# Output products of two blocks: seven products of sums for two token tiles, with merged values kept in DRAM

**Trace summary.** One profiled execution on the slowest core, in us unless ns is written; L12 is line 12 of the kernel. 1 busy time (PEld: TensorE's weight loads), 2 busy tenths in 40 slices (PEclk: granted clock), 3 DMA queues, 4 the chain that ended last, 5 costly groups with the idle time before them and its releaser, 6 DMA issues. The chain is left out here.

```text
span 3233.7 us, 43574 instructions
## 1 busy us (share of the span) xinstructions
PE 3030.6 (94%) x15436; PEld 2461.9 (76%) x15436; DVE 2020.8 (62%) x3934; ACT 1678.4 (52%) x2700; POOL 1123.7 (35%) x848
## 2 busy tenths in 40 slices
PE   7995999989997899998999979997999999989998
PEld 7994888767885567775778858876887778878787
DVE  7774889989998556555541156667654766443432
ACT  4544679855994667774111033335776577631121
POOL 3451012200221556662222233325555654532232
PEclk9997999999998899999999989998999999999999
DMA  5666433353333631105652245435444544455522
GB/s 172 204 193 199 135 106 89 103 180 112 93 94 126 220 119 48 42 24 165 171 146 102 98 150 151 149 122 194 146 139 146 191 150 127 140 169 154 150 92 91
DMA packets 426561, 436.47 MB, mean 135 GB/s; under 512 B 30976, under 2 KB 320128, under 8 KB 426240
## 3 DMA queue, kind: packets, MB, share of 16 engines
q1 hardware_dynamic: 422672, 426.65, 42.6%
q10 hardware_dynamic: 3696, 7.34, 0.6%
HBM read 277.42 MB, written 156.50 MB: 134 GB/s over the span
## 5 line engine op out<-in xcount | busy, mean ns | idle before, releaser
L1444 PE MATMUL p_pr<-p_hT,p_w_hi 128*128 128x512 f32 x896 | 354.2, 395 | 14.4 <-POOL p_w_lo L1197 9.6
L1445 PE MATMUL p_pr<-p_hT,p_w_hi 128*128 128x512 f32 x896 | 351.9, 393 | 0.0
L1446 PE MATMUL p_pr<-p_hT,p_w_lo 128*128 128x512 f32 x896 | 351.5, 392 | 0.0
L2980 PE MATMUL p_pr<-t2h_high,p_w_hi 128*128 128x512 f32 x784 | 316.0, 403 | 24.0 <-POOL p_w_lo L2729 10.8
L1725 POOL TENSOR_TENSOR a_prob<-a_prob,a_inv 128x1024 f32<-128x1024 f32 (+12 forms) x104 | 250.7, 2419 | 210.1 <-DVE a_inv L1770 209.9
L1197 POOL TENSOR_TENSOR p_w_lo<-p_w_raw,p_w_hi 128x256 fp32r<-128x256 f32 x144 | 107.4, 778 | 601.7 <-DVE p_level L1334 390.9
L2981 PE MATMUL p_pr<-t2h_low,p_w_hi 128*128 128x512 f32 x784 | 308.1, 393 | 0.0
L2982 PE MATMUL p_pr<-t2h_high,p_w_lo 128*128 128x512 f32 x784 | 307.0, 392 | 0.0
L1237 ACT ACTIVATE p_relu<-p_isc,p_level 128x2048 int8<-128x2048 f32 (+5 forms) x192 | 276.9, 1444 | 22.1 <-DVE p_level L1334 17.4
L900 PE MATMUL t_pj_ps<-t_w_hi,t_hT_slot 128*128 128x356 f32 (+2 forms) x768 | 271.6, 354 | 11.7 <-DVE t_w_lo L734 5.5
L1745 DVE CUSTOM_DVE_ANT_0 a_prob<-a_s_ps,a1n_mask 128x512 f32<-128x512 f32 (+3 forms) x320 | 189.4, 608 | 141.5 <-PE a_s_ps L1879 136.9
(11 more groups left out here) (298 smaller groups left out, 7286.0 us busy)
## 6 DMA issues: line engine op xcount, KB each, us to landing
o_gates<-s_gT SPq DMA_DIRECT2D x64, 512.0 KB, 4.9
p_w_raw<-in_w_in SPq DMA_DIRECT2D x56, 512.0 KB, 4.4
t2n_w_raw<-in_w_in SPq DMA_DIRECT2D x56, 512.0 KB, 4.9
s_hT<-t_hT_slot SPq DMA_DIRECT2D x16, 1024.0 KB, 6.4
s_qT<-t_qT_slot SPq DMA_DIRECT2D x32, 512.0 KB, 5.1
p_hT<-s_hT SPq DMA_DIRECT2D x32, 512.0 KB, 9.8
s_gT<-p_o_sb SPq DMA_DIRECT2D x64, 256.0 KB, 4.8
s_gT<-keep_tables SPq DMA_DIRECT2D x64, 256.0 KB, 4.6
```

The source lines that it names most:

```text
L1444: nc.tensor.matmul(pr[n % NPR][:], wh, hi, start=(k == 0), stop=False)
L1445: nc.tensor.matmul(pr[n % NPR][:], wh, lo, start=False, stop=False)
L1446: last = nc.tensor.matmul(pr[n % NPR][:], wl, hi, start=False, stop=(k == KD - 1))
L2980: nc.tensor.matmul(pr[bank][:], wh, hi, start=opens and k == 0, stop=False, skip_group_check=True)
```

**Starting point.**

| what | before |
|---|---|
| median of 3 runs | 3233.43 us (3232.52 to 3235.37) |
| profiled execution, its own time | 3235.39 us |
| span of the profiled execution | 3233.7 us |
| PE busy | 3030.6 us, 94% |
| DVE busy | 2020.8 us, 62% |
| ACT busy | 1678.4 us, 52% |
| POOL busy | 1123.7 us, 35% |
| mean granted TensorE clock | 0.968 of full speed |
| output products | 3 lines x 512 instructions, the first at 1690.0 us, the last ends with the second block |

**Computes.**

```python
# first block
y = g[:, :, 0] * (a @ w_branch_a[layer]) + g[:, :, 1] * (b @ w_branch_b[layer])
x = x + y @ w_out[layer]
# second block
merged = gate_a * (y_a @ w_proj_a[l]) + gate_b * (y_b @ w_proj_b[l])
y = merged @ w_out[l]
x = x + gate * _rms(y, g_post[l])
```

**Patch.** In the output stage two token tiles form a pair. The 2 x 2 blocks of inputs (tile by half of the inputs) and the 2 x 2 blocks of `w_out` (half of the inputs by half of the columns) are combined into sums, and seven products of 128 x 512 by 512 give the four quarters of the pair's result, where there were eight. The quarters are put together from three PSUM banks by copies (`keep`) and additions (`add`). The seven sums of inputs are formed and split for each pair; the seven blocks of weights once for each block. The merged values no longer stay on chip: each unit stores its slice to a DRAM buffer (`c.yT`), and each pair loads its four blocks from there. `w_out` comes in four blocks, loaded one unit ahead of the last group. One buffer of `x_in` is kept where there were two. The merge weights change their layout only. Of the diff, the core:

```diff
+def product_order(pairs):
+
+    P1, P5, P6, P2, P7, P3, P4 = range(7)
+    sequence = []
+    for p in range(pairs):
+        sequence += [(p, P1)] + ([(p - 1, P4)] if p else []) + [(p, x) for x in (P5, P6, P2, P3, P7)]
+    sequence.append((pairs - 1, P4))
+    return sequence, {product: q for q, product in enumerate(sequence)}
...
+    LATE = range(KD, RING)
+    y_raw = [pieces((in_raw, LATE), (y_raw_more, range(3))), pieces((in_raw, range(2, KD)), (beside, (KD - 1,)))]
+    y_lo = [pieces((in_lo, LATE), (y_lo_more, range(3))), pieces((in_lo, range(2, KD)), (in_hi, (KD - 1,)))]
+    y_hi = [pieces((in_hi, LATE), (y_hi_more, range(3))), pieces((in_hi, range(KD - 1)))]
...
+    def x_out(p, i):
+        if p % 2 == 0:
+            return gates[:, i].rearrange("p b n -> p (b n)")
+        return (in_raw[:, 0:2] if i else y_out[:]).rearrange("p b n -> p (b n)")
+
+    def quarter(p, x):
+        j = x % 2
+        return x_out(p, x // 2)[:, j * BANK:(j + 1) * BANK]
+
+    def banks(p):
+        n = 3 * (p % 2)
+        return [b_ps[m // 2][:, m % 2] for m in (n, n + 1, n + 2)]
+
+    def start(p):
+        return 7 * p - 1
+
+    def finish_at(n):
+        p, i = divmod(n, 2)
+        return AT[p, P4 if i else P3] + (3 if second else 1 if i else 2)
...
+            def load_wo():
+
+                if not second:
+                    sp.wait_ge(mixed, GROUPS * KB)
+                for n, r in enumerate((r11, r12, r22, r21)):
+                    k, j = (0, 0, 1, 1)[n], (0, 1, 1, 0)[n]
+                    sp.dma_start(r[:], wo[0, k * KB * P:(k + 1) * KB * P, j * BANK:(j + 1) * BANK].rearrange("(k p) n -> p k n", p=P)
+                                 ).then_inc(wo_loaded[n], 16)
+
+            def store_y(u):
+                tg, dc = divmod(u, KD)
+                sp.wait_ge(summed, u + 1)
+                sp.dma_start(c.yT[dc, :, tg * BANK:(tg + 1) * BANK], y_out[:, u % 2]).then_inc(y_stored[u % 2], 16)
+
+            def load_y(p):
+                s = p % 2
+                for b, k0, i in ((Y11, 0, 0), (S1, 0, 1), (Y22, KB, 1), (Y12, KB, 0)):
+                    t0 = (2 * p + i) * P
+                    sp.dma_start(y_raw[s][b], c.yT[k0:k0 + KB, :, t0:t0 + P].rearrange("k p t -> p k t")).then_inc(y_loaded[s], 16)
+
+            def load_x(n):
+                sp.dma_start(x_in, x_dram[rows(n), :]).then_inc(x_loaded, 16)
...
+                store_y(u)
+                if u == LAST - 1:
+                    load_wo()
+                if u == LAST + 1:
+                    sp.wait_ge(weighed, LAST)
+                    for s in (0, 1):
+                        sp.wait_ge(y_stored[s], 16 * KD // 2)
+                    load_y(0)
+            sp.wait_ge(weighed, UNITS_ALL)
             for s in (0, 1):
...
+                sp.wait_ge(y_stored[s], 16 * UNITS_ALL // 2)
+            load_y(1)
+            load_x(0)
+            for q in range(N + 6):
+                for n in range(T):
+                    if q == finish_at(n) + 1:
+                        p, i = divmod(n, 2)
+                        sp.wait_ge(out_done, n + 1)
+                        if n + 1 < T:
+                            load_x(n + 1)
+                        sp.dma_start(out_dram[rows(n), :], x_out(p, i)).then_inc(stored[2 * (p % 2) + i], 16)
+                for p in range(2, PAIRS):
+                    if q == start(p - 1) + 2:
+                        sp.wait_ge(product_done, AT[p - 2, P4] + 1)
+                        load_y(p)
...
+            low_block(P1)
+            for n, b in enumerate(NEEDED):
+                pool.wait_ge(y_hi_done[0], n + 1)
+                nc.gpsimd.tensor_tensor(y_lo[0][b], y_raw[0][b], f32(y_hi[0][b]), ALU.subtract).then_inc(y_lo_done[0], 1)
+            for b in (P5, P6, P7, P4):
+                low_block(b)
...
+            def high_y(p):
+                s = p % 2
+                act.wait_ge(y_summed, p + 1)
+                for b in NEEDED:
+                    nc.scalar.activation(y_hi[s][b], y_raw[s][b], ACT.Copy).then_inc(y_hi_done[s], 1)
+
+            def keep(p, x):
+
+                i = x // 2
+                act.wait_ge(product_done, AT[p, {X11: P1, X22: P5, X12: P6}[x]] + 1)
+                if p == 0:
+                    act.wait_ge(summed, UNITS_ALL)
+                elif p == 1:
+                    for s in (0, 1):
+                        act.wait_ge(y_stored[s], 16 * UNITS_ALL // 2)
...
+                    act.wait_ge(stored[2 * (p % 2) + i], 16 * (p // 2))
+                nc.scalar.activation(quarter(p, x), banks(p)[1 if x == X22 else 0], ACT.Copy).then_inc(kept, 1)
...
+            act.wait_ge(wo_loaded[0], 16)
+            high_block(P1)
+            high_y(0)
+            for b, n in ((P5, 1), (P6, 2)):
+                act.wait_ge(wo_summed, n)
+                high_block(b)
+            act.wait_ge(wo_loaded[3], 16)
+            act.wait_ge(weighed, LAST + 6)
+            high_block(P2)
+            act.wait_ge(wo_loaded[2], 16)
+            act.wait_ge(weighed, UNITS_ALL)
+            high_block(P3)
+            for q in range(N + 3):
+                for x, pos in ((X11, P1), (X22, P5), (X12, P6)):
+                    for p in range(PAIRS):
+                        if q == AT[p, pos] + 1:
+                            keep(p, x)
+                if q == 1:
+                    act.wait_ge(wo_summed, 3)
+                    high_block(P7)
+                if q == 2:
+                    act.wait_ge(wo_lo_done[P3], 1)
+                    high_block(P4)
...
+                for p in range(1, PAIRS):
+                    if q == start(p - 1) + 4:
+                        high_y(p)
...
+            def sum_y(p):
+                s = p % 2
+                y = y_raw[s]
+                dve.wait_ge(y_loaded[s], 64 * (p // 2 + 1))
+                step(nc.vector.tensor_tensor(y[S3], y[Y11], y[S1], ALU.subtract))
+                nc.vector.tensor_tensor(y[S1], y[S1], y[Y22], ALU.add)
+                step(nc.vector.tensor_tensor(y[S2], y[Y22], y[S3], ALU.subtract))
+                nc.vector.tensor_tensor(y[S4], y[Y12], y[S2], ALU.subtract).then_inc(y_summed, 1)
+
+            def low_y(p, some):
+                s = p % 2
+                for n in some:
+                    b = NEEDED[n]
+                    dve.wait_ge(y_hi_done[s], 7 * (p // 2) + n + 1)
+                    nc.vector.tensor_tensor(y_lo[s][b], y_raw[s][b], f32(y_hi[s][b]), ALU.subtract).then_inc(y_lo_done[s], 1)
+
+            def sum_first():
+                dve.wait_ge(weighed, LAST + 2)
+                for n in (0, 1):
+                    dve.wait_ge(wo_loaded[n], 16)
+                nc.vector.tensor_tensor(WEIGHTS_RAW[P5], r12[:], r11[:], ALU.subtract).then_inc(wo_summed, 1)
+
+            def sum_second():
+                dve.wait_ge(weighed, LAST + 4)
+                dve.wait_ge(wo_loaded[2], 16)
+                step(nc.vector.tensor_tensor(WEIGHTS_RAW[P6], r22[:], r12[:], ALU.subtract))
+                nc.vector.tensor_tensor(WEIGHTS_RAW[P6], WEIGHTS_RAW[P6], r11[:], ALU.add).then_inc(wo_summed, 1)
+                dve.wait_ge(wo_summed, 2)
+                step(nc.vector.tensor_tensor(r12[:], r22[:], r12[:], ALU.subtract))
+
+            def sum_last():
+                dve.wait_ge(wo_lo_done[P2], 1)
+                step(nc.vector.tensor_tensor(r21[:], r21[:], r12[:], ALU.subtract))
+                dve.wait_ge(wo_lo_done[P1], 1)
+                nc.vector.tensor_tensor(r21[:], r21[:], r11[:], ALU.subtract).then_inc(wo_summed, 1)
+
+            def add(p, x):
+                dve.wait_ge(product_done, AT[p, {X11: P2, X12: P3, X22: P7}[x]] + 1)
+                dve.wait_ge(kept, 3 * p + {X11: 1, X22: 2, X12: 3}[x])
+                bank = banks(p)[{X11: 2, X12: 1, X22: 0}[x]]
+                nc.vector.tensor_tensor(quarter(p, x), bank, quarter(p, x), ALU.add).then_inc(added, 1)
...
-                if u == LAST and not second:
-                    dve.wait_ge(mixed, GROUPS * KB)
-                both = [gates[:, u % 2, j].rearrange("p (t n) -> p t n", n=P) for j in range(2)]
-                nc.vector.tensor_tensor(yT[:, tg * GROUPS:(tg + 1) * GROUPS, dc], both[0], both[1], ALU.add
-                                        ).then_inc(summed, 1)
+                if u >= 2:
+                    dve.wait_ge(y_stored[u % 2], 16 * (u // 2))
+                nc.vector.tensor_tensor(y_out[:, u % 2], gates[:, u % 2, 0], gates[:, u % 2, 1], ALU.add).then_inc(summed, 1)
                 if not second and u < LAST:
...
+                if u == LAST + 2:
+                    sum_y(0)
+                if u == LAST + 3:
+                    sum_first()
+                if u == LAST + 4:
+                    sum_second()
+                if u == LAST + 6:
+                    low_block(P2)
+                    sum_last()
+            low_block(P3)
+            for q in range(N + 5):
+                for x, pos in ((X11, P2), (X12, P3), (X22, P7)):
+                    for p in range(PAIRS):
```

(200 more changed lines are left out.)

11 lines of the change are left out of this document (2 added, 9 removed).

**Outcome.** The kernel now needs 0.59% more time.

The changed kernel takes 3254.01 us (median of 4 runs, 3248.33 to 3255.70) where the kernel before took 3234.08 us beside it (4 runs): a ratio of 1.0059, 95% interval 1.0041 to 1.0076, some 19 us slower. The profiled execution is the quickest of the four, 3248.33 us with a span of 3246.6 us, so the traces have 13 us of difference to explain.

What follows compares the result with a forecast made beforehand. TensorE was taken to bound the kernel inside both output stages. Saving, seam, steady-part stalls, and ending with gate loads summed to -43.4 + 28 + 16 + 4 = +5 us, 3238 us, range 3205 to 3264.

Steps and rivals of the forecast that it cites:

- the seam: Passage from merging to output products: new waits there cost 16 us a block, less 2 us for the old seam, 28 us together.
- the last one: Last term of the sum: 4 us for the longer ending and crowded gate loads.
- the stalls inside the stage: Output stages, steady part: 0.7 us a pair in the first block, 1.5 us in the second, 16 us together.
- The saving: Output stages: 768 to 672 matrix instructions each, at 0.226 us, 21.7 us less a block, 43.4 us for both.
- The price of VectorE's sums beside GpSimd: At the seam: six operations of 128 x 2048 between the last four units take 16 to 24 us on VectorE.
- The steady part: Output stages: a pair lasts 19 us; its loads, sums, copy and subtraction must fit into five products, 13.5 us.
- The strongest way to the other side: VectorE's sums hide in the open last half of merging and loads land early: 25 us remain saved, 3208 us.

**Why the prediction came out as it did.**

**What decided it.** The change saves 96 matrix instructions in each output stage, 43.5 us in all, and the seam in front of that stage, the passage from merging to output products, takes nearly all of it back, 40.5 us; waits inside the stage, a longer ending and slower merge stages turn it into a loss. Before the changed stage gets going, VectorE has to merge the last units, form the sums of the `w_out` blocks and add merged halves, in order, and its operations on two on-chip operands stand still while GpSimd subtracts. With VectorE's work moved out from between the last units and GpSimd kept idle there, the kernel took 3231.64 us against 3254.01 us, and the ratio to the kernel before fell from 1.0059 to 0.9999.

**The direction and the range were right, the size was not.** +5 us were forecast, +19.9 us measured, and a loss of more than 0.2% had been given 0.44. Of the terms, the seam came out 12.5 us and the last one 5.9 us too small, the stalls inside the stage 2.7 us too large.

**The saving was right.** 96 x 0.226 us for each block was forecast, 43.4 us in all. The records show 192 instructions fewer, and in the first block's steady part 221 of them still start in 50 us.

**The seam was the right mechanism, and too small.** The forecast gave it 16 us a block, from 9 to 18 us of wait before P6 (the third product of the stage, the first that needs the last unit merged) and 4 us before the second pair, less 2 us for the seam before. Its own terms add up to 10 to 19 us before P6. Measured from the stage's start to the third pair, TensorE lost 24.2 and 23.2 us against its full rate (13 products are 35.3 us; they took 59.6 and 58.5), and the stage before had lost 2.7 and 4.2 us: 40.5 us net, where 28 were forecast. The term that was too small is "I take 16 us a block".

P6 came 17.8 and 16.8 us later than at full rate, near the top of the forecast's own numbers; the waits around the second pair were 4.1 and 3.7 us, as it had them, so the middle value was too low. In the first block 5.65 us of that delay stood before P5, the second product, which waited for a block of weights from GpSimd; it cost nothing more, since P6 had to wait for the last unit anyway, and in the second block, without such a wait, P6 came as late. One thing was not in the forecast, some 2.5 us a block: TensorE's clock. In 17 us with 3 matrix instructions in them the granted clock was 0.65, and in the 10 us after them 0.75, so 33 instructions started where 44 would have:

```profile
3056.00:3073.00 17.00, 0.50 (x3) 0.65 0.21 62
3073.00:3083.00 10.00, 9.85 (x33) 0.75 0.61 185
```

These are windows of the changed kernel's second block; the clock is between its two levels, 1.2 and 2.4 GHz, because the windows hold some time at each: after the wait of 16.8 us the first 12 instructions start 0.43 us apart, those behind them 0.23 us. The Trainium skill, page "TensorE: Matmul & The Clock Gate", Part 1, says that the clock halves when TensorE idles and comes back after a stretch of work; the rows agree.

**The price of VectorE's sums beside GpSimd was known, but not what it hangs on.** The forecast took 1.31 us for 1,024 columns, and 2.03 us beside GpSimd, as if GpSimd slowed VectorE down in proportion. The traces show a wait: an addition of 0.69 us took 5.07 us because GpSimd's subtraction of 4.57 us had begun 0.05 us before it. So short operations suffer most, and the forecast had priced the merged halves at 0.81 us each; the six long operations on `w_out` took 16.8 and 18.1 us, at the low end of its 16 to 24. The trace of the kernel before shows the same wait, in one of the 16 additions that the 2.03 us are the mean of:

```profile
3151.04 2.41 POOL L2154 TENSOR_TENSOR o_in_lo<-o_yT,o_in_hi 128x1024 fp32r<-128x1024 f32 x1
3152.36 2.17 DVE L2339 TENSOR_TENSOR o_gates<-o_gates,r_x_in 128x1024 f32<-128x1024 f32 x1
```

GpSimd ends at 3153.45 and the addition 1.08 us later; of the same shape, one with GpSimd idle takes 1.23 us. The Trainium skill, page "SBUF — State Buffer", section "SBUF: two separate sides", calls the port pair that VectorE and GpSimd share "an exclusive lock, not a bandwidth split"; the traces agree, with 5.07 us against 0.69 us.

**The steady part was right.** Behind the seam a pair's four loads wait until P4, the last product of the pair two places ahead, is done, and in the second block a tile's ending stands before the pair's sums. Forecast: 16 us of stalls in both blocks, most of them in the second. Measured beyond seam and rate: 3.1 us in the first block and 10.2 us in the second, 13.3 us together. With three of the four loads issued earlier the second output stage fell by 7.5 us and the kernel took 3241.51 us.

**The ending and the crowded gate loads were too small.** 4 us were forecast. The merge stages became 2.2 and 6.2 us longer, and the end after the last product 10.1 us instead of 8.6. The 4 MB of `w_out` arrive in one burst beside the gates; with them loaded eight units earlier in the second block that merge stage lasted 180.8 us instead of 185.0 (178.8 in the kernel before).

In one sum, from the two profiled executions: -43.5 + 40.5 + 13.3 + 9.9 = +20.2 us in the stages that the change touches, and -7.3 us in phases that it does not touch, 12.9 us in all, as the spans have it. The measured medians differ by 19.9 us; that this lies so near 20.2 is no proof of the sum. The strongest way to the other side, 3208 us with the sums hidden in the last half of merging and loads that land early, did not come about with this order; with VectorE's order, GpSimd's work, the loads of `w_out` and those of the pairs all changed the kernel took 3215.85 us, 0.5% faster than before.

**Open.** The changed kernel's other three runs lie 4.7 to 7.4 us above the profiled one; no trace of them exists, and what differed in them was not found out. Whether an idle GpSimd alone, with VectorE's old order, would give back as much was not tried. Nor was a GpSimd that subtracts in smaller pieces.

**What to carry to other kernels.**

Where an algorithm saves work in a stage's steady part, price its start first: how many operations must end, on which in-order engine, before the first and the second round can run. In a short stage, here 56 products, a seam that costs 20 us more than the old one leaves next to nothing of a saving of 1 in 8, 21.7 us. A wait that the profile names by its last releaser need not be the one to mend: follow the chain past it, and see whether the next wait hangs on the same late work. Long subtractions on GpSimd are no free help beside VectorE's two-operand work on chip.

**What the runs showed that was not expected.**

In each block 12 subtractions, about 16 us of work, were taken from GpSimd, which has nothing else to do at the seam, and given to the busy VectorE, and the kernel became some 8 us faster (3231.64 against 3240.49 us, ratios 0.9999 and 1.0023). VectorE's products with one operand in PSUM took 1.21 to 1.23 us with and without GpSimd beside them; only its operations with both operands in SBUF waited.
